# Expert stage of a hybrid decoder step: a second accumulator, two row buffers, straight-line code, and the sample group moved from the front of the stage to its end

## The edit

Only `experts` is changed, and the two helper steps of gelu.

- There are two accumulators, `acc[0]` and `acc[1]`, used by even and odd tiles, and two buffers each for `h2`, `x1` and `y`. PE starts tile i once the tile before the previous one has been read out (`drained` at i-1). The products of zeros are gone: the first matmul of a tile starts the sum afresh.
- DVE's `tail(i - 1)`, and ACT's, comes after the second batch of tile i, where it came after the fourth.
- gelu takes a tanh on ACT in place of the exponential; the DVE operations of a batch go from 8 to 5.
- The loops are gone: each engine's program is written out, 256 batches long. POOL reads `k.idx` directly.
- The sample group's gathers, dots, products and result come behind the last prompt tile, in buffers 0 to 7, with `acc[0]` as second copy buffer. Its gathers wait for single slots of the last tile. SP stores the results, which ACT did.

```diff
+    RING, GRP = 16, 4
+    NB = RING // GRP
...
+    BATCHES = SLOTS // GRP
+    TB = PER_TILE // GRP
...
+            @block.sync
...
+                for i in range(TILES):
+                    b, rows = i % 2, slice(i * P, (i + 1) * P)
+                    if i > 1:
+                        sp.wait_ge(p["dotted"], (i - 1) * PER_TILE)
+                    sp.dma_start(h2[b][:, :], k.h2[rows, :]).then_inc(h2l[b], 16)
+                    if i > 1:
+                        sp.wait_ge(p["x2"], i - 1)
+                    sp.dma_start(x1[b][:, :], k.x1[rows, :]).then_inc(x1l[b], 16)
+                    if i > 0:
+                        sp.wait_ge(p["y"], i)
+                        sp.dma_start(k.o["y_prompt"][0, (i - 1) * P:i * P, :], y[1 - b][:, :]).then_inc(yo[1 - b], 16)
...
+            @block.gpsimd
+                for q in range(BATCHES):
+                    if q >= NB:
+                        pool.wait_ge(p["vdone"], (q - NB + 1) * GRP)
+                    for n in range(q * GRP, (q + 1) * GRP):
+                        pool.indirect_dma_start(out=UV[n % RING][:, :], out_offset=None, in_=uv_dram,
+                                                in_offset=bass.IndirectOffsetOnAxis(ap=k.idx[:, n:n + 1], axis=0)).then_inc(uvl[q % NB], 16)
                 pool.wait_ge(s["idxT"], 1)
                 for n in range(NS):
+                    pool.wait_ge(p["vdone"], SLOTS - RING + n + 1)
...
+            @block.tensor
+                for q in range(BATCHES):
+                    i, first = q // TB, q % TB == 0
+                    if first and i > 1:
+                        pe.wait_ge(p["drained"], i - 1)
+                    pe.wait_ge(uvl[q % NB], turn(q) * 16 * GRP)
+                    for n in range(q * GRP, (q + 1) * GRP):
+                        pe.wait_ge(p["diag"], n + 1)
+                        j = n % PER_TILE
+                        for b in range(2):
+                            last = nc.tensor.matmul(acc[i % 2][:, b, :], dg[:, n % RING, :], V[n % RING][:, b * 512:(b + 1) * 512],
+                                                    start=(j == 0), stop=(j == PER_TILE - 1))
+                        last.then_inc(p["vdone"], 1)
+                    if q % TB == TB - 1:
+                        pe.wait_ge(p["vdone"], (q + 1) * GRP)
+                        pe.sem_inc(p["summed"], 1)
                 pe.wait_ge(s["h2s"], 16)
                 pe.wait_ge(s["nsel"], 1)
+                pe.wait_ge(p["drained"], TILES - 1)
                 for n in range(NS):
                     at_least(pe, s["dots"], n - 1)
...
+            @block.vector
+                def tail(i):
+                    b = i % 2
+                    dve.wait_ge(p["summed"], i + 1)
+                    dve.wait_ge(x1l[b], 16 * (i // 2) + 16)
+                    at_least(dve, yo[b], 16 * (i // 2))
+                    nc.vector.tensor_tensor(y[b][:, :], flat(acc[b]), g2m[:, 0, :], ALU.mult).then_inc(p["drained"], 1)
...
+                for q in range(BATCHES):
+                    i = q // TB
+                    if q % TB == 0:
+                        dve.wait_ge(h2l[i % 2], 16 * (i // 2) + 16)
+                    dve.wait_ge(uvl[q % NB], turn(q) * 16 * GRP)
...
+                    gelu_argument(nc, step, a[:, quad(q)], t[:, quad(q)], uu[:, quad(q)]).then_inc(p["g_u"], 1)
+                    dve.wait_ge(p["g_tanh"], q + 1)
+                    step(nc.vector.scalar_tensor_tensor(out=t[:, quad(q)], in0=uu[:, quad(q)], scalar=1.0, in1=a[:, quad(q)], op0=ALU.add, op1=ALU.mult))
+                    at_least(dve, p["diag"], (q - NB + 1) * GRP)
...
+                    if q % TB == 1 and q > TB:
+                        tail(i - 1)
+                tail(TILES - 1)
                 for n in range(NS):
                     dve.wait_ge(s["bc"], n + 1)
                     dve.wait_ge(uvs[n], 16)
```

More of the change, by code:

```diff
@@ L1466, in experts @@
         wm = f.sb("ex_wm", [P, NS, NS])
[L1467 to L1468 removed]
+        a, t, uu, w = (f.sb("ex_" + n, [P, RING]) for n in ("a", "t", "u", "w"))
+        dg = f.sb("ex_diag", [P, RING, P])
         rs, sq_junk = f.sb("ex_rs", [P, 2]), f.sb("ex_sq_junk", [P, D])
[L1470 to L1472 removed]
+        acc = [f.ps(f"ex_acc{b}", [P, 2, 512]) for b in range(2)]
+        bc = f.ps("ex_bc", [P, 2, 512])
         tp = f.ps("ex_tp", [P, 2 * NS])
@@ L1475, in experts, with quad, turn @@
         eye8 = misc[:, C_PICK + NS * NS:C_PICK + 2 * NS * NS].rearrange("p (n m) -> p n m", m=NS)
-        accf = acc[:, :, :].rearrange("p b n -> p (b n)")
+        flat = lambda ps: ps[:, :, :].rearrange("p b n -> p (b n)")
+        bcs = [bc, acc[0]]
         SL = slice(0, NS)
-        p = {n: k.sem("ep_" + n) for n in ("h2_l", "x1_l", "dotted", "g_steps", "g_u", "g_exp", "w", "diag", "vdone", "zero", "acc_t", "x2", "sq", "v_steps", "root", "y",
-                                           "y_out", "summed", "staged", "dots_done")}
+        def quad(q):
+            return slice((q % NB) * GRP, (q % NB + 1) * GRP)
+        def turn(q):
+            return q // NB + 1
         with nc.Block() as block:
@@ L1489, in _ @@
                 sp.dma_start(fg[:, :], k.i["final_g"].to_broadcast([P, D])).then_inc(s["mod"], 16)
[L1490 to L1507, removed]
@@ L1514, in _ @@
                 pool.wait_ge(s["idxT"], 1)
                 for n in range(NS):
[L1516 to L1536, removed]
+                    pool.wait_ge(p["vdone"], SLOTS - RING + n + 1)
+                    pool.indirect_dma_start(out=UV[n][:, :], out_offset=None, in_=uv_dram, in_offset=bass.IndirectOffsetOnAxis(ap=idxT[:, n:n + 1], axis=0)).then_inc(uvs[n], 16)
             @block.tensor
             def _(pe):
-                pe.sem_inc(p["vdone"], HALF)
@@ L1548, in _ @@
                     for b in range(2):
-                        last = nc.tensor.matmul(bc[n % 2][:, b, :], nsel[:, n, :], h2[SL, b * 512:(b + 1) * 512], start=True, stop=True)
+                        last = nc.tensor.matmul(bcs[n % 2][:, b, :], nsel[:, n, :], h2[0][SL, b * 512:(b + 1) * 512], start=True, stop=True)
                     last.then_inc(s["bc"], 1)
@@ L1563, in _ @@
[L1563 to L1577, removed]
@@ L1579, in _ @@
             @block.scalar
             def _(act):
+                def tail(i):
+                    act.wait_ge(p["x2"], i + 1)
+                    nc.scalar.activation(sq_junk[:, :], y[i % 2][:, :], ACT.Square, accum_out=rs[:, 0:1]).then_inc(p["sq"], 1)
+                    act.wait_ge(p["v_steps"], 2 * i + 2)
+                    nc.scalar.activation(rs[:, 1:2], rs[:, 0:1], ACT.Sqrt).then_inc(p["root"], 1)
+                for q in range(BATCHES):
+                    act.wait_ge(p["g_u"], q + 1)
+                    nc.scalar.activation(uu[:, quad(q)], uu[:, quad(q)], ACT.Tanh, scale=GELU_C).then_inc(p["g_tanh"], 1)
+                    act.wait_ge(p["w"], q + 1)
+                    for n in range(q * GRP, (q + 1) * GRP):
+                        at_least(act, p["vdone"], n + 1 - RING)
+                        nc.scalar.activation(dg[:, n % RING, :], ident, ACT.Copy, scale=w[:, n % RING:n % RING + 1]).then_inc(p["diag"], 1)
+                    if q % TB == 1 and q > TB:
+                        tail(q // TB - 1)
@@ L1586, in _ @@
                 act.wait_ge(s["var"], 1)
                 nc.scalar.activation(rs[SL, 1:2], rs[SL, 0:1], ACT.Sqrt).then_inc(s["root"], 1)
[L1590 to L1599, removed]
@@ L1609, in tile @@
-                def tile(i):
-                    head(i, 0)
-                    if not (isinstance(i, int) and i == 0):
-                        tail(i - 1)
-                    with act.Fori(1, PH) as h:
-                        head(i, h)
-                first_then_loop(act, TILES, tile)
-                tail(TILES - 1)
-                act.wait_ge(p["y_out"], 16 * TILES)
             @block.vector
             def _(dve):
-                nc.vector.memset(zb[:, :], 0.0).then_inc(s["tiles_done"], 1)
@@ L1623, in _ @@
-                nc.vector.memset(zr[:, :], 0.0).then_inc(s["tiles_done"], 1)
                 link = chained(dve, s["steps"])
@@ L1691, in tile @@
-                def tile(i):
-                    dve.wait_ge(p["h2_l"], 16 * i + 16)
-                    head(i, 0)
-                    if not (isinstance(i, int) and i == 0):
-                        tail(i - 1)
-                    with dve.Fori(1, PH) as h:
-                        head(i, h)
-                first_then_loop(dve, TILES, tile)
-                tail(TILES - 1)
+                nc.vector.scalar_tensor_tensor(out=y[0][SL, :], in0=y[0][SL, :], scalar=rs[SL, 1:2], in1=fg[SL, :], op0=ALU.mult, op1=ALU.mult).then_inc(s["y"], 1)
```

124 lines of the change are left out of this document (52 added, 72 removed).

## The program it belongs to

```python
a = gelu(einsum('td,thkd->thk', h2, u[e]))       # 128 dot products for each token
out = einsum('thk,thkd->td', gate * a, v[e])     # 128 weighted rows, summed
x = x + g2 * out                                 # then one final RMSNorm
```

## Baseline

| what | us |
|---|---|
| median of 3 runs (6012.90 to 6025.08) | 6021.64 |
| the profiled execution, by its own time | 6026.74 |
| span of its trace, first to last instruction | 6025.0 |
| begin of the expert stage in the trace | about 3244.5 |
| PE matmuls of L1573 (4,096, with 4,096 weight loads) | 1978.6 busy |
| DVE dot products of L1660 (1,024) | 1194.0 busy |
| issuing gathers, L1530 (1,024) | 1021.8 busy |

### Its profile

One profiled execution on the slowest core, in us unless ns is written; L12 is line 12 of the kernel. 1 busy time (PEld: TensorE's weight loads), 2 busy tenths in 40 slices (PEclk: granted clock), 3 DMA queues, 4 the chain that ended last, 5 costly groups with the idle time before them and its releaser, 6 DMA issues. The chain is left out here.

```text
span 6025.0 us, 43079 instructions
## 1 busy us (share of the span) xinstructions
PE 4640.9 (77%) x11996; PEld 2153.3 (36%) x12036; DVE 2743.5 (46%) x6909; ACT 958.2 (16%) x2096; POOL 1084.9 (18%) x1104
## 2 busy tenths in 40 slices
PE   6999999995766767787774876767676776767687
PEld 2444444443444444443321332323232332323232
DVE  2000000003333335389996665656566565656555
ACT  1000000002222221121110111111111111111111
POOL 0000000000000000000001443434343343434342
PEclk8999999996677676798886998989898998989899
DMA  7143443363010004311103998989899898989898
GB/s 249 51 149 124 149 147 126 116 205 137 30 52 32 33 33 150 156 45 45 40 9 157 415 422 364 422 368 422 367 422 422 366 422 364 422 365 422 367 422 347
DMA packets 246732, 1409.20 MB, mean 234 GB/s; under 512 B 23291, under 2 KB 75171, under 8 KB 109796
## 3 DMA queue, kind: packets, MB, share of 16 engines
q0 software_dynamic: 148896, 1083.11, 43.4%
q1 hardware_dynamic: 72118, 272.53, 12.9%
q10 hardware_dynamic: 25664, 52.88, 2.3%
HBM read 1341.66 MB, written 159.08 MB: 249 GB/s over the span
## 5 line engine op out<-in xcount | busy, mean ns | idle before, releaser
L1573 PE MATMUL ex_acc<-ex_UV,ex_diag 128*128 128x512 f32 x4096 | 1978.6, 641 | 489.9 <-ACT ex_diag L1599 489.9
L1660 DVE CUSTOM_DVE_ANT_0 ex_UV<-ex_UV,ex_h 128x1024 f32<-128x1024 f32 x1024 | 1194.0, 1222 | 916.7 <-DMA ex_UV<-in_peer_uv,ex_idx 874.8
L1573 PEld LDWEIGHTS ex_acc<-ex_UV,ex_diag 128*128 128x128 f32 x4096 | 820.0, 205 | 1647.7 <-issue 972.0
L1530 POOL DMA_INDIRECT ex_UV<-in_peer_uv,ex_idx x1024 | 1021.8, 998 | 1658.5 <-PE ex_acc L1573 1370.9
L390 PE MATMUL z_ps<-win,hT 128*128 128x464 f32 x3024 | 1189.0, 554 | 16.8 <-ACT z_stage L372 11.8
L390 PEld LDWEIGHTS z_ps<-win,hT 128*128 128x128 f32 x3024 | 539.2, 179 | 665.9 <-issue 649.1
L720 DVE TENSOR_SCALAR mx_xb<-mx_O,mx_ab 128x128 f32<-128x128 f32 x32 | 9.0, 344 | 1235.9 <-PE mx_O L533 1235.9
L1599 ACT ACTIVATE ex_diag<-misc,ex_w 128x128 f32<-128x128 f32 x1024 | 327.0, 390 | 295.8 <-DVE ex_w L1673 295.8
L1594 ACT ACTIVATE ex_u<-ex_u 128x4 f32<-128x4 f32 x256 | 52.5, 205 | 1922.0 <-DVE ex_u L1442 1922.0
L1516 POOL DMA_INDIRECT ex_UV<-in_peer_uv,ex_idxT x8 | 7.6, 953 | 1869.0 <-DVE ex_idxT L1628 1866.9
L372 ACT COPY z_stage<-z_ps 128x464 f32<-128x464 f32 x189 | 102.8, 545 | 1103.3 <-PE z_ps L390 1077.4
(11 more groups left out here) (331 smaller groups left out, 3705.7 us busy)
## 6 DMA issues: line engine op xcount, KB each, us to landing
out_kv_w_sample<-in_cache_kv_w SPq DMA_DIRECT2D x8, 8188.0 KB, 41.9
win<-in_w_in SPq DMA_DIRECT2D x21, 1856.0 KB, 10.1
z_scratch<-z_stage ACTq DMA_DIRECT2D x21, 1856.0 KB
ada<-in_ada_w SPq DMA_DIRECT2D x12, 2048.0 KB, 8.1
ex_UV<-in_peer_uv,ex_idx POOLq DMA_INDIRECT x1024, 18.0
out_kv_w_sample<-in_cache_kv_w SPq DMA_DIRECT2D x8, 2044.0 KB, 16.9
mx_zg<-z_scratch SPq DMA_DIRECT2D x8, 1544.0 KB, 7.2
mx_zq<-z_scratch SPq DMA_DIRECT2D x8, 1536.0 KB, 10.1
```

What stands on the lines that cost most here:

```text
L1530: pool.indirect_dma_start(out=UV[n][:, :], out_offset=None, in_=uv_dram, in_offset=bass.IndirectOffsetOnAxis(ap=idx[b][:, n:n + 1], axis=0 ...
L1573: last = nc.tensor.matmul(acc[:, b, :], dg[:, n, :], V[n][:, b * 512:(b + 1) * 512], start=False, stop=False)
L1660: nc.vector.tensor_tensor_reduce(out=U[n], in0=U[n], in1=h2[:, :], scale=1.0, scalar=0.0, op0=ALU.mult, op1=ALU.add, accum_out=a[:, n:n + ...
```

## Expected

The prediction took DMA gathers at 422 GB/s as the bound, lost for a while at tile boundaries. Its terms, -157.3 - 19.9 - 1.4 + 45.5 = -133.1 us, gave a median of 5889 us, range 5865 to 5940.

## On the chip

Change in run time: -1.7%.

The changed kernel takes 5921.27 us (median of 4 runs, 5915.28 to 5924.75), the kernel before 6022.23 beside it: a ratio of 0.9834 [0.9817, 0.9851]. The forecast was 5889 us, in the range of 5865 to 5940. The direction and most of the size came true; 32 us of the gain are missing, and the experiments are about them.

What follows compares the result with a forecast made beforehand.

Steps and rivals of the forecast that it cites:

- the tails at full price: Tile boundaries: each DVE tail costs its 6.6 us uncovered, up to 46 us in all, giving 5935 us; chance 0.10.
- The dry spells: First gather to last batch's landing: 157.3 us lost against 422 GB/s, 140 at seven boundaries, 17 at the front; all won.
- Tails at nothing: Tile boundaries: DVE's 6.6 us tail makes the next batch 3.5 us late, within 14.5 us of cover, so costs nothing.
- the tails still cost something: Rival at tile boundaries: the queue does not really hold three batches, so tails cost up to 46 us, 5935 us; chance 0.10.
- the boundary stays: Rival at tile boundaries: another order holds PE at a tile's begin, the 140 us remain, 6029 us; chance 0.05.
- gelu, the zeros, the index copies: Each batch or tile: fewer DVE operations, PE products and POOL copies lie within the 14.5 us of cover, gaining nothing there.
- Straight-line code at zero: All 256 written-out batches: fetching their code was taken to cost zero, with one microsecond per fetch kept for the rival.
- The 418 GB/s there: 320 us of the first tile, kernel before: rate beside three instruction-queue packets, giving at most 3.0 us, one microsecond each.
- Code fetches: Rival, whole stream: fetches queued behind gathers stop engines and use up the cover; 256 fetches give 6145 us; chance 0.07.
- the cover: At each buffer refill: 29.8 us of queued DMA work less 15.3 us from landing to reissue, 14.5 us to absorb delays.
- The sample's move: Front and end: -1.4 and -19.9 us before the last prompt landing, +45.5 after it, where 71.6 us replace 26.1.

Runs made afterwards that it cites:

- late tails: The changed kernel with DVE's and ACT's tails after the fourth batch of the new tile, as before the change: 5926.01 us, ratio 0.9839.
- DVE in loops: The changed kernel with DVE's batches in loops again, PE, ACT and POOL still written out: 5905.09 us, ratio 0.9804.
- more code on DVE: The changed kernel with 28 more waits, for a value reached long ago, behind each batch's four dot products on DVE: 5957.60 us, ratio 0.9895.

## Looking back

### Why the forecast was near, and where it failed

The result lies in the stated range, but above the 5875 to 5902 of the forecast's own terms. The range reached so far up for the tails at full price; the tails cost nothing, and something else filled that place. That the range held is luck in this respect.

*The dry spells* (-157.3): right in the main. Counted as there, from the first gather's issue to the last prompt landing, 157 us were lost against 422 GB/s before, and 18.5 after (2608.3 less 1092.9 / 0.422 = 2589.8). With two accumulators the cause is gone (late tails: no change); but the forecast did not see that the tail's place alone would do it.

*Tails at nothing*: right; after the fourth batch or the second, 5926.01 and 5921.27. At each of the first four boundaries two landings are late by 3.75 to 3.77 us together, and the 1.57 MB of `h2`, `x1` and `y` that move there take 3.73 at 422 GB/s, so nothing is left for a tail. The rivals "the tails still cost something" and "the boundary stays" fall with it. *gelu, the zeros, the index copies* at nothing: no sign of a cost; not tried by themselves.

*Straight-line code at zero*: this is the step that failed ("I take zero, near the row, and keep one microsecond per fetch for the rival"). The zero was an estimate: the earlier trace rows gave a bound of one microsecond a packet, and nothing before the change showed the zero. What the runs showed in its place is 33 packets for PE written out against 4 in loops, at no cost, and 29 of 0.33 us for DVE against nine, at 1.0 us a step. A packet of DVE's code costs 1.0 us, and its 27 steps are 27 of the 32.7 us. That the bound of one microsecond a fetch, from the earlier trace rows, had this size is luck. The 418 GB/s there are the end of the front's dry spell; in the 300 us behind it, with two of the three fetches (at 3355 and 3577), the rate is 422 (kernel before, columns as above):

```profile
3320.00:3340.00 20.00, 20.00 (x48) 8.76 (x48) 13.34 (x35) 2.97 (x10) 11.87 (x11) 1.00 0.92 370
3340.00:3640.00 300.00, 223.07 (x455) 91.41 (x454) 181.24 (x479) 44.47 (x150) 122.69 (x126) 0.90 1.01 422
```

The rival "Code fetches" had the price, but one fetch for each of 256 batches where DVE has 29, and the wrong path: no wait in the trace shows an engine that stops for its code and uses up the cover. As I read the landings, the packets hold up the one DMA engine that carries them, and the cover is of no use there: DVE starts a batch with its last part, and the lag of that part behind the first, 9.5 us at batch 16, had grown to 19.6 at batch 112 and stood at 17.3 to 20.0 in the batches of the table after it. Counted as bytes over 16 engines, the 0.39 MB recorded on queue 14 would be 0.9 us. For PE the forecast's zero held: 33 packets or 4, 16,384 B each, 5921.27 and 5919.08 us. For DVE it didn't: 8,192 B to a packet, 1.0 us each, and loops 16 us faster.

Of the other 5.7 us, 3.4 lie in the first batch: it lands 20.9 us after the first gather's issue, and the 7.38 MB of its rows and of the transfers beside it take 17.5 at 422 GB/s. 4.7 us pass there before the first data (3.0 in the kernel before); the forecast, at the full rate from the issue on, had no term for this. Some 2 stay open. With DVE in loops, 12.6 are over the forecast: 8 for its own packets, 3.5 in the first batch, 1 open.

*The sample's move*: the end came as worked out, 72.1 for 71.6: tail 6.5 (6.6), dots 23.4 (22.9), paced by L1551 at 3.41, sum 16.9 (16.4), result 6.5 (6.5). The forecast's own terms made the move a loss of 7 (45.5 against 19.9 + 17 + 1.4), and it is 12 to 13 by the medians. One part of the gain is smaller than forecast: some of the sample's rows are fetched before the last prompt batch has landed, by the DMA engines that don't lag, as I read it. 1092.9 MB had moved by then in the changed kernel, 1087.0 in the forecast: 5.9 / 0.422 = 14 us of the sample's 19.9 were not saved. With the 7 this makes 21, and the traces have 19.7; with DVE in loops 1090.0 MB had moved, 7 us not saved, 14 in all, and the traces have 14.8. The 32.7 us and these are the same thing seen twice: 18.5 lost and 14 spent on the sample.

### What to carry to other kernels

Where DMA sets the time, ask which landing ends the wait: in this stream (413 to 421 GB/s in the page's full slices) the last of a batch's 64 parts came 1.0 us later beside a packet of 8 KB, and 19 such steps fewer gave 20.1 us (DVE in loops), where the bytes of all packets on that queue are 0.9 us over 16 engines. Keep the loops on an engine whose code packets delay the stream, as DVE's did here; unroll only where it buys something. And try the cheapest edit first: moving the tail by two batches was worth 141 us (6023.69 to 5882.42), more than the rewrite with its second accumulator, moved sample and straight-line code.

### What the runs showed that was not expected

- An 8,192 B packet of DVE's code took 0.33 us in the records, but the last part of a batch came 1.0 us later beside it, 27 and again some 57 times. What the other 0.7 us are stays open.
- SP's packets, of the same size and on the same queue, the others of 0.31 us there, and in the changed kernel PE's of 16,384 B (1.07 us each) set nothing back that could be seen. In the kernel before, where first and last part lie 8.5 to 9.2 us apart in the batches of the table, one batch lands 0.75 us late beside a packet of PE's (at 3576.9 us). Whether these packets go by other DMA engines than DVE's, and so do not meet the laggard, was not shown: the trace doesn't name the engine of a packet.
- A DMA share of 1.01 does not mean the full rate: it stood beside 422 and 413 GB/s alike (DVE in loops and more code on DVE, 5000 to 5300 us).
